# Sigmoid gates, later stores, other orders around the heads, an output projection in two pairs of banks, and channel sums on GpSimd

### Which function is being tuned?

```python
def _layer(x, moba_fn, cv_hist, ffn_hist, ...):
    h = _rmsnorm(x, g_pre_mix)
    z = h @ w_in + b_in
    q, k, v, cva, cvg = jnp.split(z, [D_ATTN, 2 * D_ATTN, 3 * D_ATTN, 3 * D_ATTN + D_CV], axis=-1)
...
    attn = moba_fn(q, k, v)
    glu = cva * jax.nn.sigmoid(cvg)
    glu_ext = jnp.concatenate([cv_hist, glu], axis=1)
    c = _causal_dwconv(glu_ext, w_cv_dw, b_cv_dw)
    c = jax.nn.silu(_layernorm(c, g_cv_ln, b_cv_ln))
    c = c @ w_cv_pw + b_cv_pw
    mix = jnp.concatenate([attn, c], axis=-1) @ w_out
    x = x + _rmsnorm(mix, g_post_mix)
    h = _rmsnorm(x, g_pre_ffn)
    u = h @ w_up
    u_ext = jnp.concatenate([ffn_hist, u], axis=1)
    u = _causal_dwconv(u_ext, w_ffn_dw, b_ffn_dw)
    gate, val = jnp.split(u, 2, axis=-1)
    f = (jax.nn.silu(gate) * val) @ w_down
    x = x + _rmsnorm(f, g_post_ffn)
```

### What does the change do?

The gate is one Sigmoid on ScalarE instead of an Exp there and an add and a reciprocal on VectorE, and a tiny Exp activation stands ahead of the exponentials. The loads of the convolution's history are issued one tile earlier. The stores of new keys and the convolution's states stand after more loads of the same sample, and the stores of values in the next one. In the LayerNorm, GpSimd adds the four channel tiles, and TensorE multiplies the sum with ones once. In the heads' steps some VectorE and ScalarE steps change places. The output projection uses two pairs of banks in turn, its sample tile stands before tile 3, and the up projection is split at column 256 instead of 288, so that its first halves need the first two token tiles.

```diff
@@ names and places
+        chSum = home("chSum", 49016, TOK)
+        MIXED = [(0, 0), (0, 1), (1, 0), (1, 1), (2, 0), (2, 1), (3, 0), (4, 0), (4, 1), (3, 1)]
+        PLACE = (0, 1, 2, 4, 3)
+        FH = 256
-        bank8 = [OB, SM, TB0, TB1, SC0, SC1, Z0, Z1]
+        bank8 = [OB, SM, TB0, TB1, Z0, Z1, SC0, SC1]
+        mix_banks = [(Z0, Z1), (SC0, SC1)]
@@ sync: the stores
                 load_v(8 * b + 5)
-                if b == 4:
+                load_v(8 * b + 6)
+                if b == 5:
                     sp.wait_ge(s["v2_home"], 4)
                     sp.wait_ge(s["vs_put"], 1)
                     sp.dma_start(rows("v_p"), vP[:, 0:4, :]).then_inc(s["stored_v"], 16)
...
-                    sp.wait_ge(s["knat_put"], TT)
-                    sp.dma_start(rows("k_p"), kNat[:, :, :]).then_inc(s["stored_k"], 16)
...
-                load_v(8 * b + 6)
                 if b < NB - 2:
                     load_k(8 * b + 17)
...
+                if b == 4:
+                    sp.wait_ge(s["knat_put"], TT)
+                    sp.dma_start(rows("k_p"), kNat[:, :, :]).then_inc(s["stored_k"], 16)
...
                 if b < NB - 1:
                     for c in range(8 * b + 8, 8 * b + 12):
                         load_v(c)
@@ tensor: LayerNorm's statistics and the output projection
-            def statistics(what, done, banks):
+            def statistics(done, banks):
                 for half in range(2):
-                    for c in range(CT):
-                        ins = pe.matmul(banks[half][:, 0:HALF], ones[:, :], what[:, c, half * HALF:(half + 1) * HALF],
-                                        start=(c == 0), stop=(c == CT - 1))
-                    ins.then_inc(done, 1)
+                    pe.matmul(banks[half][:, 0:HALF], ones[:, :], chSum[:, half * HALF:(half + 1) * HALF],
+                              start=True, stop=True).then_inc(done, 1)
...
             def mix_half(t, nh, part):
                 m = tok(t)
-                if part == 0 and t:
-                    pe.wait_ge(s["t1_put"], 2 * (t - 1) + nh + 1)
+                bank = mix_banks[t % 2][nh]
+                if part == 0:
+                    if t == 1:
+                        pe.wait_ge(s["nb_ready"], 3 * NB)
+                        pe.wait_ge(s["s_put"], 4 * NB)
+                    elif t:
+                        pe.wait_ge(s["t1_put"], 2 * (t - 2) + nh + 1)
@@ tensor: after the loop
             mix_half(3, 0, 0)
+            turn_out(NB - 1)
             mix_half(3, 0, 1)
-            turn_out(NB - 1)
+            h2_tile(2)
+            pe.wait_ge(s["mix_put"], 1)
+            pe.wait_ge(s["ot_put"], NB)
+            for n in range(4):
+                mix_half(4, n // 2, n % 2)
             mix_half(3, 1, 0)
             mix_half(3, 1, 1)
-            pe.wait_ge(s["ot_put"], NB)
-            h2_tile(2)
 
             def up_group(f, n):
                 half, u = n // 2, n % 2
+                cols = (slice(0, FH), slice(FH, TOK))[half]
                 if f >= 2:
                     pe.wait_ge(s["ux_put"], 4 * (f - 2) + n + 1)
+                elif f == 1 and half == 0:
+                    pe.wait_ge(s["m4_put"], u + 1)
+                elif f == 1:
+                    pe.wait_ge(s["t1_put"], 8 + u + 1)
...
-            pe.wait_ge(s["h2_put"], 6)
-            pe.wait_ge(s["den_inv"], NB)
+            pe.wait_ge(s["h2_put"], 4)
+            pe.wait_ge(s["ot_put"], NB)
             pe.wait_ge(s["wu_lo"], 1)
             up_group(0, 0)
             up_group(0, 1)
-            pe.wait_ge(s["mix_put"], 1)
-            for n in range(4):
-                mix_half(4, n // 2, n % 2)
-            h2_tile(3)
+            h2_tile(4)
             pe.wait_ge(s["wu_lo"], 2)
             up_group(1, 0)
+            h2_tile(3)
             up_group(1, 1)
-            h2_tile(4)
             pe.wait_ge(s["h2_put"], 2 * TT)
@@ scalar: gates, and orders
-                act.activation(sig[:, half * HALF:(half + 1) * HALF], Z[half][:, 0:HALF], ACT.Exp,
-                               bias=nbg[:, i:i + 1], scale=-1.0).then_inc(s["g_exp"], 1)
+                act.activation(sig[:, half * HALF:(half + 1) * HALF], Z[half][:, 0:HALF], ACT.Sigmoid,
+                               bias=b_in[:, 16 + i:17 + i]).then_inc(s["g_exp"], 1)
...
+            me.then(act.activation(small[:, 31:32], epsr, ACT.Exp))
             taps(3)
             exps(0)
...
+                elif b == 6:
+                    sigmoids()
                 put_scores(b + 1, 0)
...
+                    p_exps(h + 3)
                     p_turned(h + 2)
-                    p_exps(h + 3)
...
             h2_upper(1)
             put_out(NB - 1)
+            split_up(0)
             h2_upper(2)
-
+            split_up(1)
+
+            mix_squares(4)
+            row_root(4)
             mix_squares(3)
             row_root(3)
-            split_up(1)
+            h2_upper(4)
             h2_upper(3)
-            mix_squares(4)
-            row_root(4)
-            h2_upper(4)
@@ vector: gates, and orders
-            def gate(i):
-                dve.wait_ge(s["g_exp"], 2 * i + 2)
-                dve.tensor_scalar(sig[:, :], sig[:, :], 1.0, None, ALU.add).then_inc(s["sig_ready"], 1)
-                dve.wait_ge(s["sig_ready"], 2 * i + 1)
-                dve.reciprocal(sig[:, :], sig[:, :]).then_inc(s["sig_ready"], 1)
...
                 own_part(b + 1)
+                if b == 6:
+                    dve.wait_ge(s["sg_put"], 1)
+                    dve.tensor_tensor(conv[:, :, :], conv[:, :, :], sq[:, :, :], ALU.mult).then_inc(s["c_ready"], 1)
...
-                elif b == 5:
-                    dve.wait_ge(s["sd_put"], 2)
-                    dve.reciprocal(sd[:, :], sd[:, :]).then_inc(s["sd_inv"], 1)
                 reduce_scores(b + 1, 1)
                 if h is not None:
                     p_sums(h + 1)
                 turn_k(b + 1, 6)
+                turn_k(b + 1, 7)
                 if h is not None:
                     p_stats(h + 2)
-                turn_k(b + 1, 7)
+                if b == 5:
+                    dve.wait_ge(s["sd_put"], 2)
+                    dve.reciprocal(sd[:, :], sd[:, :]).then_inc(s["sd_inv"], 1)
...
             put_h2(2)
+            mix_rows(4)
+            scale_rows(4)
             mix_rows(3)
             scale_rows(3)
+            put_h2(4)
             put_h2(3)
-            mix_rows(4)
-            scale_rows(4)
-            put_h2(4)
@@ gpsimd
+            def sum_channels(what):
+                me.then(pool.tensor_tensor(chSum[:, :], what[:, 0, :], what[:, 1, :], ALU.add))
+                me.then(pool.tensor_tensor(chSum[:, :], chSum[:, :], what[:, 2, :], ALU.add))
+                pool.tensor_tensor(chSum[:, :], chSum[:, :], what[:, 3, :], ALU.add).then_inc(s["sum_ready"], 1)
+
+            sum_channels(conv)
             normalize(3)
...
-            pool.tensor_tensor(sq[:, :, :], conv[:, :, :], conv[:, :, :], ALU.mult).then_inc(s["sq_ready"], 1)
+            me.then(pool.tensor_tensor(sq[:, :, :], conv[:, :, :], conv[:, :, :], ALU.mult))
+            sum_channels(sq)
```

More of the change, by code:

```diff
@@ L418, in _ @@
                         sp.dma_start(x1[t][:, :], a["x_prompt"][0, t * P:(t + 1) * P, :]).then_inc(s["xa_loaded"], 16)
+                if b == 4:
+                    sp.wait_ge(s["knat_put"], TT)
+                    sp.dma_start(rows("k_p"), kNat[:, :, :]).then_inc(s["stored_k"], 16)
+                    sp.dma_start(a["k_s"][0].rearrange("b t h d -> (b t) (h d)"), kNs[0:TS, :]).then_inc(s["stored_ks"], 16)
+                    sp.wait_ge(s["glun_put"], 2)
+                    sp.dma_start(a["cv_p"][0, 0], cvT[0][0:CW - 1, :]).then_inc(s["stored_cv"], 16)
+                    sp.dma_start(a["cv_s"][0][:, CW - 1 - NT:CW - 1, :], cvT[1][0:TS, :]).then_inc(s["stored_cv"], 16)
                 if b < NB - 1:
@@ L465, in _ @@
             sp.wait_ge(s["stored_k"], 16)
-            sp.wait_ge(s["stored_v"], 16)
+            sp.wait_ge(s["stored_v"], 16 * 2)
             sp.wait_ge(s["stored_ks"], 16)
-            sp.wait_ge(s["stored_cv"], 16 * 4)
+            sp.wait_ge(s["stored_cv"], 16 * 3)
             sp.wait_ge(s["stored_ffn"], 16 * 2)
@@ L795, in h2_tile @@
                 m = tok(t)
-                pe.wait_ge(s["h2_ready"], t + 1)
+                pe.wait_ge(s["h2_ready"], PLACE[t] + 1)
                 if t == 0:
@@ L800, in h2_tile @@
                     if t:
-                        pe.wait_ge(s["h2_raw"], 2 * t + j - 1)
+                        pe.wait_ge(s["h2_raw"], 2 * PLACE[t] + j - 1)
                     for k in range(4):
@@ L840, in fill @@
                             pe.wait_ge(s["ot_put"], 5)
-                            pe.wait_ge(s["sq_ready"], 1)
-                            statistics(sq, s["st2_done"], TB)
+                            pe.wait_ge(s["sum_ready"], 2)
+                            statistics(s["st2_done"], TB)
                     elif u == 2:
@@ L855, in fill @@
```

(102 more changed lines are left out.)

54 lines of the change are left out of this document (22 added, 32 removed).

### What did one profiled run look like?

How to read it: one execution, slowest core, us unless ns; L and a number is a source line. 1 busy time by engine, 2 the same in 40 slices (tenths; PEclk the granted TensorE clock), 3 DMA queues, 4 the chain that set the end, 5 groups by cost and what they waited for, 6 DMA issues and landing times.

```text
span 1012.8 us, 19639 instructions
## 1 busy us (share of the span) xinstructions
PE 926.6 (91%) x7520; PEld 706.0 (70%) x7520; DVE 638.3 (63%) x949; ACT 443.6 (44%) x893; POOL 446.8 (44%) x401
## 2 busy tenths in 40 slices
PE   5897999999988688889898789999999999999996
PEld 4554765555555455555455589999999999788884
DVE  4668785655558539662226468888888889424225
ACT  4464777777766336432312233333333332234333
POOL 1333768686845134300003345555555554333441
PEclk9998999999999799799899989999999999999998
DMA  9995999999998968995943112222222221222222
GB/s 344 346 402 187 377 362 380 379 387 355 363 334 314 331 209 265 356 339 189 271 125 98 42 43 84 83 84 84 84 84 84 84 84 42 83 83 84 83 79 93
DMA packets 134599, 205.06 MB, mean 202 GB/s; under 512 B 10097, under 2 KB 55154, under 8 KB 134080
## 3 DMA queue, kind: packets, MB, share of 16 engines
q1 hardware_dynamic: 134027, 202.69, 57.8%
q10 hardware_dynamic: 479, 1.13, 0.3%
HBM read 198.46 MB, written 5.68 MB: 202 GB/s over the span
## 4 chain that ended last, share of the span: by engine, by line
PE 68%; ACT 8%; POOL 6%; DVE 6%; issue 4%; DMA 4%; SPq 4%; POOLq 0%; ACTq 0%; DVEq 0%
PE tp L924 7%; PE z L924 6%; PE sc L924 6%; PE z L779 6%; POOL conv L1912 4%; PE z L649 4%; PE ob L924 4%; PE sc L551 4%; PE sm L924 3%; PE ob L613 3%; PE tp L955 3%; PE z L955 3%; PE ob L955 3%; PE z L636 2%; PE z L761 2%
## 5 line engine op out<-in xcount | busy, mean ns | idle before, releaser
L1912 POOL TENSOR_TENSOR conv<-conv,prod 128x576 f32<-128x576 f32 x120 | 170.5, 1421 | 101.4 <-ACT prod L1156 86.1
L1502 DVE STREAM_TRANSPOSE kT<-kN 128x2048 f32<-128x2048 f32 x64 | 146.0, 2298 | 53.6 <-DMA kN<-in_cache_k 39.9
L1155 ACT ACTIVATE prod<-glu,consts 128x512 f32<-128x512 f32 x124 | 89.2, 719 | 54.0 <-POOL conv L1912 43.7
L1958 POOL TENSOR_TENSOR wulo<-wu,wuhi 128x2048 fp32r<-128x2048 f32 x22 | 102.5, 4661 | 12.8 <-ACT wuhi L1223 12.8
L1976 POOL TENSOR_TENSOR wdlo<-wd,wdhi 128x1024 fp32r<-128x1024 f32 x22 | 58.7, 2670 | 83.4 <-ACT wdhi L1429 83.4
L649 PE MATMUL z<-hT,wz 128*128 128x512 f32 x192 | 85.4, 598 | 0.0
L1842 DVE TENSOR_TENSOR cvo<-cvo,sg 128x576 f32<-128x576 f32 x22 | 85.0, 3861 | 0.0
L551 PE MATMUL sc<-kT,qS 128*32 128x256 f32 x1024 | 65.3, 399 | 11.2 <-DVE kT L1502 7.1
L613 PE MATMUL ob<-vN,pT 128*32 128x128 f32 x2048 | 72.4, 289 | 2.1 <-DMA vN<-in_cache_v 1.8
L613 PEld LDWEIGHTS ob<-vN,pT 128*32 128x32 f32 x2048 | 58.8, 141 | 20.9 <-issue 15.8
L1954 POOL TENSOR_TENSOR h2lo<-h2raw,h2hi 128x512 fp32r<-128x512 f32 (+1 forms) x10 | 11.4, 1164 | 135.2 <-ACT h2hi L1250 135.2
(11 more groups left out here) (325 smaller groups left out, 2467.9 us busy)
## 6 DMA issues: line engine op xcount, KB each, us to landing
kN<-in_cache_k SPq DMA_DIRECT2D x256, 256.0 KB, 4.9
vN<-in_cache_v SPq DMA_DIRECT2D x256, 256.0 KB, 4.3
wu<-in_w_up SPq DMA_DIRECT2D x44, 512.0 KB, 4.7
wd<-in_w_down SPq DMA_DIRECT2D x22, 512.0 KB, 3.8
wz<-in_w_z SPq DMA_DIRECT2D x20, 512.0 KB, 6.9
wo<-in_w_out SPq DMA_DIRECT2D x1, 4096.0 KB, 15.3
xA<-in_x_prompt SPq DMA_DIRECT2D x4, 512.0 KB, 6.6
wq<-in_w_qkv SPq DMA_DIRECT2D x1, 2048.0 KB, 14.6
```

Source lines behind the costliest of these rows:

```text
L1155: act.activation(dst[:, 0:TP_], glu[:, i, j:j + TP_], ACT.Copy, scale=w_cv[:, i, j:j + 1])
L1502: dve.transpose(kT[:, u % 4, :, :].rearrange("p c (i k) -> p i c k", i=4), kN[:, c % 3, :, :].rearrange("p i (c k) -> p i c k", k=32)).the ...
L1912: pool.tensor_tensor(conv[:, i, :], conv[:, i, :], prod[:, n % 2, :], ALU.add).then_inc(s["prod_used"], 1)
L1958: pool.tensor_tensor(wulo[f % 2][:, :, :], wu[f % 2][:, :, :, :].rearrange("p k u n -> p k (u n)"), wuhi[f % 2][:, :, :].bitcast(F32), ALU ...
```

### How long did it take before?

| what | us |
|---|---|
| median of three runs (lowest, highest) | 1016.22 (1012.92, 1019.4) |
| the profiled execution's own time | 1014.6 |
| its span in the profile | 1012.8 |
| TensorE matmul busy | 926.6 (91%) |
| VectorE busy | 638.3 (63%) |
| ScalarE busy | 443.6 (44%) |
| GpSimd busy | 446.8 (44%) |

### What did the forecast say?

Bounds in turn: cache loads to about 420 us, TensorE broken by normalization waits from 480 to 600 us, then TensorE's gapless feed-forward. Terms 4 + 5 + 2 + 14 = 25 us gave 991 us, range 976 to 1006.

### Did it help?

Run time went down by 3.1%.

The changed kernel takes 987.09 us (median of four runs, 981.59 to 990.26) against 1014.57 us for the kernel before on the same chip. The ratio is 0.9688 with a 95% interval of 0.9651 to 0.9726: 27.5 us by the medians, and about 32 us by the ratio. The ratio of the two medians themselves is 0.9729, just above that interval, so a few tenths of a per cent between two ratios carry little weight. Each ratio in this document is to the kernel before on the same chip. The profiled execution took 990.26 us, with a span of 988.5 us.

The account below looks back on a forecast made before the run.

Parts of the forecast that it names:

- the start of the feed-forward: First up-projection group to step 2: 10 of about 15 us of waits and slow clock go; 4 us more before 552.94 us.
- the split at column 256: Up projection: columns split 256 and 320 have the same sum as two of 288, so the later feed-forward is unchanged.
- the LayerNorm's ones products: LayerNorm on TensorE: ones products shrink to a quarter, saving 4.7 us of 6.27 on the chain.
- The later stores: Stores moved later: counted only within 5 us for the LayerNorm's stage, together with the reordered steps.
- the 5 us for the LayerNorm's stage: LayerNorm stage: smaller ones products, reordered steps and later stores together counted at 5 us.
- the loads as the bound up to about 420 us: Up to about 420 us: cache loads bound, DMA engines full from 120 to 300 us; there only earlier load starts count.
- The earlier sigmoid of sample 6: Sample 6: its sigmoid placed earlier was counted at 2 us.
- The gates: Second gate, between first sample's softmax and next keys: 4 us, where TensorE idles 3.81 us; the other gates nothing.
- The way in which it was to end slower: Late GpSimd sums stall TensorE and ScalarE, loads slip, 256-column groups keep 288's pace, 320 pay more: about 1030 us; slower 0.04.

### Why was the prediction right in its total, and where its terms missed?

The main cause is the start of the feed-forward: the output projection in two pairs of banks, its sample tile moved ahead of tile 3, and an up projection that starts with two token tiles done. The stretch from the first output projection to the first down projection fell from 393 to 379 us, and with only this part put back the stretch was 395 us and the kernel took 997.96 us, about 10.6 us of the gain. Second come the stores of new keys and values, moved behind the key loads: with them alone put back it took 994.8 us, about 6 us of the gain. The parts put back one at a time lose some 21 us by their ratios, of 27.5 to 32 us in all; the rest isn't assigned to a part.

- The start of the feed-forward was forecast at 14 us, 10 of them after the first group of the up projection and 4 ahead of it. Between one profile of each kernel it gave 17.2 - 7.0 = 10.2 us after that group (47.7 to 30.5 us, less the samples' projection, which moved ahead), and 4.8 us ahead of it (88.96 us to 91.16 us, which now holds these 7.02 us). The waits named, for normalized rows and for banks, were the ones that went: TensorE's idle time from the output projection to step 2 of the up projection fell from 17.1 to 7.4 us and the granted clock of the last part rose from 0.89 to 1.00. With this part alone put back, four waits of 4.3, 3.6, 2.2 and 2.0 us and a clock of 0.86 were there again.
- The forecast that the split at column 256 leaves the later feed-forward alone was nearly right. Two steps take 25.60 us (602.19 to 627.79) where they took 25.44 (627.90 to 653.34), and from step 2 to the down projection the kernel lost 1.5 us. A group of 256 columns doesn't keep the pace of 288, as was feared: it took 2.88 us where one of 288 took 3.16.
- The step that failed is the LayerNorm's ones products, matmuls with ones that add up the channels. They were counted at 4.7 us because their 6.27 us stood on the chain of waits. With only the 16 products put back on TensorE the kernel took 987.27 us, the same as with the sums on GpSimd (987.09). TensorE gets to its next wait for ScalarE earlier and little further: the transposes behind it started 0.26 us apart in the two profiles. The 6.27 us were also long for a reason that is no property of the products. TensorE had idled for 7.66 us shortly before, and the granted clock was 0.65 there; in a second profile of the same kernel the same 16 records took 4.15 us.
- The later stores were given no price of their own: with the changed orders they shared what was left of the 5 us for the LayerNorm's stage beside these 4.7, that is 0.3 us. They were the larger part. The key turn's wait of 9.47 us became 0.40, came back at 8.33 with the stores alone put back, and 5.5 to 6 us of it reach the end. The prediction had named the loads as the bound up to about 420 us; what it passed over is that at 320 us 8 us of store issues stood in the queue ahead of keys that VectorE was about to need.
- The earlier sigmoid of sample 6 was forecast at 2 us, and the other step orders were part of the 5 us; with these orders alone put back the output projection came 4.0 us later in one profile and the kernel took 989.88 us, which the timing can't tell from the change.
- The gates were forecast at 4 us. On VectorE and TensorE these are there where they were looked for: the wait of 3.8 us at 87.27 us went, and came back with the gates alone put back; the keys of sample 2 turn 3.0 to 4.0 us earlier, and 5.1 us later with the gates put back. How much of that lead lasts through the full DMA engines up to 310 us is not settled. The keys of chunk 44 turned at 304.62 and 311.07 us in two profiles of the kernel before, and at 313.06 in the changed one, so nothing of it is seen there; with the gates put back they turned at 315.50, and the whole kernel lost 2.6 us, within the uncertainty.

So that a total of 25 us met 27.5 was in part luck: one term of 4.7 us was nothing, and one that had been given next to nothing was 6. The way in which it was to end slower, GpSimd's sums coming late and stalling TensorE and ScalarE, didn't come: TensorE waited only 0.21 us ahead of its first products of these sums, and that for ScalarE, and not at all ahead of the second ones.

### What carries over to other kernels?

Put stores behind the loads that the next steps need, on the same queue, even where the DMA share over a long stretch is below one (0.84 from 300 to 420 us here): look for the first consumer's wait, not the share. Where a stretch is broken by waits between two dense ones, set its length against the work in it; the difference was the largest term here and came out best. Take a piece on the chain at its full length only after a look at what the same engine waits for next.

### What was not expected of the hardware?

The loads' stretch from 120 to 310 us (key chunk 16 to 44) took 186 us and 191 us in two executions of one program, at a DMA share of 1.00 (359 GB/s from 120 to 300 us in the second); a lead of 4 us is hard to follow through it.

A group of 24 matmuls (float32r, 128 weights columns each) took 2.88 us with 256 columns, and two of 320 took 7.04 us: 120.0 and 146.7 ns for one, 0.417 ns for a column and 13.3 ns for each matmul besides; one of 288 columns took 131.7 ns, 1.6 ns under that line. The Trainium skill ("TensorE: Matmul & The Clock Gate", section "Back-to-back issue gap") gives N / 2.4 + 2.5 ns for matmuls by themselves at the full clock, and about 131 ns at 512 columns for a stream with weight loads, which it says is paced by both. The trace agrees with the first on the cost of a column, and has 13.3 ns besides instead of 2.5. Against the second, matmuls of 320 columns with weight loads took 146.7 ns here, and the measurement decides.
